# Four state products moved into a norm on TensorE, in place of three matmuls nobody reads

### Which function is being tuned?

```python
def step(R, inp):
    qi, ki, vi = inp
    inner = jnp.einsum('bhid,bhjd->bhij', qi, ki) * decay_mask
    o = jnp.einsum('bhij,bhje->bhie', inner, vi) + jnp.einsum('bhid,bhde->bhie', qi * q_decay, R)
    R = R * chunk_decay + jnp.einsum('bhjd,bhje->bhde', ki * k_decay, vi)   # the state: four heads of 128 x 256
    return R, o
...
x = layer_norm(DEEPNORM_ALPHA * x + merged @ w_o, ln_g[1], ln_b[1])         # the second norm
x = layer_norm(DEEPNORM_ALPHA * x + 0.5 * swiglu(x, ffn_wi[1], ffn_wo[1]), ln_g[2], ln_b[2])
```

### Which lines change?

The four products of the second sample state run in the norm, each after an own-state product or an unread one. Of the five unread products two are left, and they write bank 4. The sample products write the two block banks that are free there, so blocks u0 and g1 wait for the state updates that read them; VectorE does these updates in two halves inside the norm, and the prompt-state update straight after it.

```diff
@@ own_rows_order
-            out += [("SO", 0), ("OT", KT - 1), ("SO", 1), ("LN", 0)]
+            out += [("SO", 0), ("OT", KT - 1), ("SO", 1), ("LN", 0), ("SU", 1)]
...
-        if (kind, i) == ("g", 1):
-            out.append(("SU", 1))
@@ GpSimd, "SU"
-                    pool.wait_ge(st_ready, 1 + i)
+                    pool.wait_ge(st_ready, 1 + 2 * i)
@@ VectorE, "SU"
+                elif kind == "SU" and i == 0:
+                    state_update(0, 0, 3)
+                    state_update(0, 1, 4).then_inc(st_ready, 1)
                 elif kind == "SU":
-                    if i:
...
+                    dve.wait_ge(own_state, 1)
+                    dve.wait_ge(rin_ready, KT)
+                    for h in range(HR):
+                        hs = slice(h * DV, (h + 1) * DV)
+                        ins = stt(r_out[:, hs], r_in[:, hs], CD_PROMPT[h], bank(7 - h // 2, P, h % 2 * DV, DV))
+                    ins.then_inc(rout_ready, 1)
@@ VectorE, "LN"
                     nc.vector.tensor_scalar(diag_own, ident[:], rs[:, 0:1], None, ALU.mult).then_inc(diag_ready, 1)
+                    state_update(1, 0, (NUMBER["g", 0] + 1) % 3).then_inc(st_ready, 1)
                     dve.wait_ge(x2t_done, 1)
...
+                    state_update(1, 1, (NUMBER["g", 0] + 2) % 3).then_inc(st_ready, 1)
@@ TensorE, gemm
+                elif (kind, j) == ("u", 0):
+                    pe.wait_ge(st_ready, 2)
+                elif (kind, j) == ("g", 1):
+                    pe.wait_ge(st_ready, 3)
@@ TensorE, "SO"
-                    for h in range(2 * i, 2 * i + 2):
-                        ins = mm(bank(7 - i, P, h % 2 * DV, DV), k_own[:, h * DK:(h + 1) * DK], v_own[:, h * DV:(h + 1) * DV],
-                                 start=True, stop=True)
+                    for q in range(4 if i else 2):
+                        if q < 2:
+                            h = 2 * i + q
+                            ins = mm(bank(7 - i, P, q * DV, DV), k_own[:, h * DK:(h + 1) * DK], v_own[:, h * DV:(h + 1) * DV],
+                                     start=True, stop=True)
+                            if h == HR - 1:
+                                ins.then_inc(own_state, 1)
+                        else:
+                            mm(bank(4, n=DV), k_own[:, 0:DK], v_own[:, 0:DV], start=True, stop=True)
+                        if i:
+                            ins = mm(bank((NUMBER["g", 0] + 1 + q // 2) % 3, P, q % 2 * DV, DV), k_m[0:SR, (HR + q) * DK:(HR + q + 1) * DK],
+                                     v_smp[0:SR, q * DV:(q + 1) * DV], start=True, stop=True)
                     if i:
-                        ins.then_inc(own_state, 1)
-                        for _ in range(FILLERS):
-                            mm(bank((NUMBER["g", 0] + 1) % 3, n=DV), k_own[:, 0:DK], v_own[:, 0:DV], start=True, stop=True)
+                        ins.then_inc(su_done, 1)
@@ TensorE, "SU"
-                elif kind == "SU":
-                    pe.wait_ge(x2_act, KT // 2)
-                    pe.wait_ge(x2_dve, 1 + KT // 2)
-                    sample_state(1, (3, 4))
```

More of the change, by code:

```diff
@@ L54 @@
 WARM_MATMULS = 9
-FILLERS = 5
 FIRST = ((0, 0, 0), (2, 0, 2), (1, 1, 0), (3, 1, 2), (0, 7, 4), (2, 7, 6), (1, 6, 4), (3, 6, 6))
```

### Where does the old version spend its time?

The page is one execution under the profiler, slowest core; times in us unless marked ns, Lnnn a source line. Parts: engine busy times, 40 slices in busy tenths (PEclk is TensorE's granted clock), DMA queues, the critical chain, the costliest instruction groups (busy, mean ns, idle before and its releaser), DMA issues.

```text
span 1068.2 us, 15992 instructions; the slowest of 8 cores (1062.0 to 1068.2 us)
## 1 busy us (share of the span) xinstructions
PE 1048.4 (98%) x5715; PEld 902.1 (84%) x5715; DVE 595.7 (56%) x852; ACT 308.2 (29%) x501; POOL 51.1 (5%) x97
## 2 busy tenths in 40 slices
PE   8999999999999999999999999999999999999996
PEld 6888888888888888877787888868998899899995
DVE  5866757666675775657897897870025203420013
ACT  5432223222223222354444462321226210200000
POOL 0100000000000000000001101001010000100000
PEclk9999999999999999999999999999999999999998
DMA  8242442433334232799746364100655578698861
GB/s 267 72 116 81 118 119 79 118 99 116 89 93 144 74 99 87 222 271 272 244 146 208 99 187 135 63 1 24 201 183 179 157 230 264 203 292 265 272 230 64
DMA packets 72525, 165.14 MB, mean 155 GB/s; under 512 B 6668, under 2 KB 29404, under 8 KB 71036
## 3 DMA queue, kind: packets, MB, share of 16 engines
q1 hardware_dynamic: 65520, 135.88, 42.5%
q0 software_dynamic: 6784, 28.18, 7.2%
q10 hardware_dynamic: 144, 0.07, 0.0%
HBM read 141.60 MB, written 22.74 MB: 154 GB/s over the span
## 4 chain that ended last, share of the span: by engine, by line
PE 92%; DMA 4%; DVE 2%; issue 1%; ACT 1%; SPq 1%; DVEq 0%; ACTq 0%
PE ps L1718 24%; PE ps L1493 20%; PE ps L1495 20%; PE ps L1494 20%; DMA b_raw<-in_ffn_wo 3%; PE ps L1498 2%; PE ps L1716 1%; PE ps L1655 1%; DMA wa<-in_ffn_wi 1%; DVE b_lo L1037 0%; PE ps L1839 0%; PE ps L1724 0%; DVE h_lo L1036 0%; DVE y L950 0%; PE ps L1868 0%
## 5 line engine op out<-in xcount | busy, mean ns | idle before, releaser
L1493 PE MATMUL ps<-xc_hi,u_hi 128*128 128x512 f32 x608 | 236.9, 390 | 1.8 <-DVE xc_lo L996 1.7
L1494 PE MATMUL ps<-xc_lo,u_hi 128*128 128x512 f32 x608 | 236.5, 389 | 0.0
L1495 PE MATMUL ps<-xc_hi,u_lo 128*128 128x512 f32 x608 | 236.5, 389 | 0.0
L1493 PEld LDWEIGHTS ps<-xc_hi,u_hi 128*128 128x128 f32 x608 | 114.1, 188 | 26.1 <-issue 2.6
L1494 PEld LDWEIGHTS ps<-xc_lo,u_hi 128*128 128x128 f32 x608 | 114.1, 188 | 23.8
L1495 PEld LDWEIGHTS ps<-xc_hi,u_lo 128*128 128x128 f32 x608 | 114.1, 188 | 23.7
L1493 PE MATMUL ps<-b_hi,h_hi 128*128 128x512 f32 x308 | 120.7, 392 | 5.0 <-DVE b_lo L1037 4.9
L1495 PE MATMUL ps<-b_hi,h_lo 128*128 128x512 f32 x308 | 120.0, 389 | 0.0
L1494 PE MATMUL ps<-b_lo,h_hi 128*128 128x512 f32 x308 | 119.8, 389 | 0.0
L1718 PE MATMUL ps<-x,w_slot 128*128 128x144 f32 (+1 forms) x672 | 101.5, 293 | 0.0
L1718 PEld LDWEIGHTS ps<-x,w_slot 128*128 128x128 f32 x672 | 89.5, 190 | 3.1 <-issue 1.6
(11 more groups left out here) (312 smaller groups left out, 1332.3 us busy)
## 6 DMA issues: line engine op xcount, KB each, us to landing
w_slot<-in_w_own SPq DMA_DIRECT2D x128, 512.0 KB, 5.0
wa<-in_ffn_wi SPq DMA_DIRECT2D x43, 512.0 KB, 6.9
h_raw<-h_spill SPq DMA_DIRECT2D x77, 256.0 KB, 3.9
h_spill<-tm POOLq DMA_DIRECT2D x11, 1024.0 KB, 5.9
b_raw<-in_ffn_wo SPq DMA_DIRECT2D x33, 256.0 KB, 6.4
h_spill<-u_h POOLq DMA_DIRECT2D x11, 512.0 KB, 5.0
b_t<-in_ffn_wo SPq DMA_DIRECT2D x22, 256.0 KB, 6.2
y<-in_x_rows SPq DMA_DIRECT2D x8, 512.0 KB, 6.2
```

Of the source, the lines that this page charges most:

```text
L1493: mm(out, a_hi, b_hi, start=first, stop=False, skip_group_check=onto)
L1494: mm(out, a_hi, b_lo, start=False, stop=False, skip_group_check=onto)
L1495: return mm(out, a_lo, b_hi, start=False, stop=last, skip_group_check=onto)
```

### How long did it take before?

| | |
|---|---|
| time, median of 2 runs | 1080.43 us (1071.15 and 1089.7) |
| profiled execution, its own time | 1069.75 us |
| its span, slowest core (cores 1062.0 to 1068.2) | 1068.2 us |
| TensorE busy | 1048.4 us (98%) |
| VectorE busy | 595.7 us (56%) |
| ScalarE busy | 308.2 us (29%) |
| share of the chain that ended last | TensorE 92%, DMA 4%, VectorE 2% |
| granted TensorE clock, mean of each core | 0.993 to 0.997 |

### What happened to the run time?

Change in run time: +0.33%.

| | before | changed |
|---|---|---|
| time, median | 1069.35 us (15 runs) | 1072.87 us (16 runs) |
| ratio, with its 95% interval | | 1.0033 (1.0023 to 1.0044) |
| granted TensorE clock, mean of each core of the profiled execution | 0.993 to 0.997 | 0.990 to 0.996 |
| stretch S, per core | 103.92 us on all eight | 104.70 to 109.47 us, mean 106.54 |

1069.35 us is the base here, in the place of the 1080.43 us that was known ahead. Some executions of every kernel here (1089.7 us among them) are longer because the clock of one die or of both is lower throughout, and every ratio leaves them out (10 of the 15 runs count before, 13 of the 16 changed) while the medians of the table hold them. A ratio of 1.0033 is 3.5 us more.

What follows compares the result with a forecast made beforehand. TensorE's unbroken chain was taken to bound the end: -1.92 + 0.43 = -1.5 us, taking the profiled 1069.75 us to 1068.3 and the lower time, 1071.15, to 1069.7. Predicted 1070 us, range 1066 to 1081.

Steps and rivals of the forecast that it cites:

- four products of the second sample state leave the weight blocks: Between blocks g1 and u1: removing the separate group of four sample-state products takes 1.92 us off TensorE's chain.
- one product more stands in the norm: In the norm: eight products (two own, two unread, four sample) instead of seven, adding about 0.43 us.
- nothing waits: Late part: nothing waits on a transfer and bank waits are met in time; extra TensorE waits cost at most one or two tenths.
- run at the same pace as the 128-row ones: Sample products: 16-row products take as long as 128-row ones, from eight instructions in 1.92 us with the group's start.
- the start of the group: Sample group in the trace of before: its start was counted within the 1.92 us for eight instructions.
- the moved products come off the end whole: From second norm to last down product: TensorE work removed shortens the end by its full time, absent new waits.
- the added one is on the path: In the norm: transposing products follow the unread ones at once, so the longer row pushes the norm by about 0.4 us.
- VectorE's updates fit: Around the norm: two state updates (about 0.7 us) fit in 2.33 us idle, the other two and prompt-state updates (1.41 us) before 928.44.
- The feared way to a slower kernel: Updates delay VectorE behind bank hand-overs and the row holds the norm longer; gaps add 2 us, net 0.5 us slower, 1070.3 us.

### Why was the prediction wrong?

The prediction said: the time of the end is TensorE's; four products of the second sample state leave the weight blocks (-1.92 us), one product more stands in the norm (+0.43 us), nothing waits, so -1.5 us. The kernel became 3.5 us slower (ratio 1.0033, interval 1.0023 to 1.0044). The range of 1066 to 1081 us holds the 1072.87 us measured by its width, which came from two runs 18.6 us apart, and not by the mechanism; the direction was wrong.

**The main cause is the 16-row sample products, alternated with 128-row ones in the norm.** The row ahead of the norm is own, sample, own, sample, unread, sample, unread, sample; own and unread products have 128 rows, sample ones 16. With these four products given 128 rows of the core's own keys and values, and order, waits and VectorE's updates left alone, the time from the start of this row to the end of the weight blocks fell from a mean of 106.54 us over the cores to 102.25, against 103.92 before the change. In reverse, the kernel before with nothing changed but three of its five unread products cut to 16 rows and alternated with the 128-row ones took 1.0057 times its time. Two costs add up:

- *Each change of rows costs TensorE about 0.2 us.* The prediction took it that 16-row products "run at the same pace as the 128-row ones". Inside a group they do, 0.43 us each. In the alternating row each takes 0.62 us, as the next weights are not loaded ahead: the weight load sits idle for 0.33 us where it crosses from 128*128 to 16*128. The row plus the first half of the norm, whose products have 16 rows, took 5.06 + 1.69 = 6.75 us at full clock, and 3.69 + 1.88 = 5.57 us with the whole row at 128 rows: 1.18 us for six more changes (seven inside the row, one less behind it). The clue stood in the trace of before: four sample products took 1.92 us, four of the same pace 4 x 0.43 = 1.73, and the 0.19 us put down to "the start of the group" was one such change. The weight loads there show the same 0.33 us where the norm's 16-row products begin and where the blocks resume behind the sample group:

```profile
919.98 1.86 PEld L1912 LDWEIGHTS ps<-rot_c,y 16*128 16x128 f32 x16 [0.33 <-issue]
...
932.01 4.09 PEld L1718 LDWEIGHTS ps<-x2T,w_slot 128*128 128x128 f32 x33 [0.33 <-issue]
```

The Trainium skill says in "TensorEngine Tiling (Array Packing)", section Key Properties, that changing the tiling mode, not just the tile, drains TensorE. The trace agrees in kind, with 0.19 to 0.20 us each, if a change of a product's rows is such a change of mode; it costs the same from 128 to 64 rows (0.63 us a product).

- *The granted clock fell from 2.4 to 1.2 GHz.* This step was missing altogether. The sum priced the three unread products taken out only by their time, and put the clock at nothing. In the changed kernel every core lost the clock: its mean over the 24 us from the start of the row was 1.00 on all cores before, and 0.93 on the four least hit and 0.72 on the two worst cores after; on the slowest core it stood at 0.50 from about 916 to 930 us. It was no accident of the profiled execution: in each of 14 executions of the changed kernel the lowest mean clock of a core was 0.990 to 0.992, and in twelve of the kernel before no core was below 0.994. At full clock the stretch would be 102.25 + 1.18 = 103.43 us, so the clock cost 106.54 - 103.43 = 3.1 us in the mean, and 6.0 us on the worst cores. TensorE showed itself just as busy in both kernels, 23.27 of 24 us: busy time did not give the fall away, the granted clock did. The Trainium skill, "TensorE: Matmul & The Clock Gate", Part 1, says that a monitor sets the clock by how busy the engine has been recently. The two levels agree with this trace. The busy time of the profile, though, was the same with and without the fall, and rows made the difference.

Sum over the mean stretch: -1.92 + 0.43 = -1.49 forecast; with the row at 128 rows and no fall it measured 102.25 - 103.92 = -1.67, as the blocks also lost the change of rows behind the sample group (they took 94.69 us, and 6.24 + 1.92 + 88.64 = 96.80 before, 2.11 less and not 1.92); plus 1.18 for the changes and 3.11 for the clock is +2.62 us, and 103.92 + 2.62 is the 106.54 us measured. The kernel's time is that of its slowest core and rose a little more, 3.5 us.

What was right: that the moved products come off the end whole (and 0.19 us with them), that the added one is on the path, and that VectorE's updates fit. With the products grouped, 128-row ones first, two cores kept their clock and reached 102.25 us; the other six lost it later, and the whole kernel took 1.0004 times the time before (0.9994 to 1.0015), neither a gain nor the loss. The feared way to a slower kernel, updates holding back the bank hand-overs, did not come: all these waits were still there with the four products at 128 rows, and nothing was lost.

How far the gaps take part in the fall of the clock is open. With all eight products at 16 rows and no gap it fell on all eight cores, so few rows suffice. The gaps alone do not bring it down as far: with the four sample products at 64 rows the gaps were the same, and the clock cost 104.48 - 103.60 = 0.9 us. But four 16-row products in one group, with a gap only at its start, cost 103.46 - 102.25 = 1.2 us of clock, and the same four alternated cost 3.1. The grouping also changed where they stand, and no run takes gaps and place apart.

### What carries over to other kernels?

A small product is not only its own duration. Count the changes of row count around it (about 0.2 us each here) and group products of one shape. Matmuls that nobody reads can hold up the granted clock: three of the five cut to 16 rows and alternated cost 4.1 us here, 2.9 of them by the clock. Before some of them are replaced by useful products, ask whether these fill as many rows, and read the clock in windows on every core, since busy time won't show it.

### What did the runs show that was not expected?

- With TensorE equally busy by the profile and without gaps in the row, the number of rows that the products fill moves the clock: all eight at 128 rows, no core fell; at 64, five of eight; at 16, all eight.
- The fall begins at another point on each core, in the same execution: the same instructions took 104.70 us on one core and 109.47 on another, and the kernel's time is that of the slowest core. Before the change all eight agreed within 0.01 us.
- A change of rows costs the same to 64 rows as to 16: the stretch at full clock was 103.60 us with 64 rows alternating against 102.25 with 128 rows in the whole row, 1.35 us for seven changes more, 0.19 each.
